# Encoder layer, first stage: the first tile's rows in two halves of the model dimension, every low weight part on VectorE

## The chip, the cores and the metric

The kernel runs on one core of one Trainium2 chip. The metric is the device time of one execution in microseconds (us). The engines are TensorE (PE in the rows, its weight loads PEld), VectorE (DVE), ScalarE (ACT), GpSimd (POOL) and SyncE (SP, which only issues transfers here). They run their own instruction lists in order and meet at semaphores.

## The reference

One layer of an encoder for two requests (1024 and 256 rows of 1024 numbers, all fp32): a modulated RMSNorm, one combined projection, two kinds of attention, an output projection, a second modulated RMSNorm with a mixture of experts, and a last norm. Only the head of it matters here:

```python
mod = jnp.dot(jax.nn.silu(c), w_ada) + b_ada          # six vectors of 1024 for each request
sh1, sc1, g1, sh2, sc2, g2 = jnp.split(mod, 6, axis=-1)
h = rmsnorm(x, ln1_g) * (1 + sc1) + sh1
proj = jnp.dot(h, w_in)                               # 1024 x 2304: q, k, v of group A, then q, k, v of group B
```

After that the rotary embedding goes over the q and k columns, and q and k of group B are normed first.

## The kernel before

The program is a row of stages, each closed by a barrier of all engines. The change lies in the first, `stage_projection` (lines 119 to 688). It does four things.

**The first two modulation vectors** (shift `sh1`, scale `sc1`) are needed before any row can be projected. `w_ada`'s first 2048 columns come in eight slices of 1 MB (line 264), two slices to each half vector of 512. PE first puts the bias into four banks `pp[0..3]` (line 642: four matmuls of one row, `pair` against the bias), then multiplies each slice by the silu of c (`vector_slice`, line 618). ACT copies a finished bank to SBUF (`keep_sum`, line 401), PE spreads request 0's row over the 128 partitions (`spread_vector`, line 629) and takes request 1's row apart (`other_vector`, line 632).

**The first tile** (128 rows, `t = 0`). `gained` = x * rstd * ln1_g is made early on DVE (line 540, which needs ln1_g loaded as 128 copies, line 268). When the scale is spread, DVE makes h = (1 + sc1) * gained + sh1 half by half (lines 551 and 555), PE transposes all of it (line 597, `h[:, k:D:KC]`, every eighth column), ACT takes a rounded high part and DVE the remainder as the low part (lines 386 and 468). After that DVE makes the modulated gain `a1` for all later tiles (line 568).

**The projection.** Ten tiles (`tiles`, `order`) by five column blocks of `w_in` (four of 512 columns, one of 256). A product is three matmuls: high by high, high by low weight, low by high weight (line 685), for each of eight parts k of the model dimension: 24 matmuls a block. `w_in` is split once, during tile 0, in 18 pieces of 128 x 1024 numbers (`PIECES`): ACT writes a piece's high part (`split_w`, line 396; a block's pieces behind the copy-out of the block two before), then its low part is subtracted (`split_low`, line 207). Of each of the first four blocks the fourth piece is subtracted on POOL, the rest on DVE, where each block's pieces stand just ahead of the DVE work on the block before: rotary work (`rope_a`, lines 481 to 485), norm of group B (`norm_b`) and `take_row` (which moves finished modulation rows out of PSUM).

**The other modulation vectors** run beside the tiles. After every second block PE does two `modulate` steps (line 610) on the next two loads of a two-buffer ring of weights. The place of block n of tile t in this sequence is its slot: slot 0 is (0,0), slot 1 (0,1), slot 3 (0,3), slot 4 (0,4). `modulate(0)` and `modulate(1)` stand behind slot 1, `modulate(2)` and `modulate(3)` behind slot 3.

The order of SP's list matters: `load_ring(0)` and `load_ring(1)` stand behind all of `w_in`; `load_ring(2)` and `load_ring(3)`, which PE wants behind slot 3, stand in SP's list behind the store of block (0,0), and that store waits for `staged[0]`, which `rope_a` of block (0,0) on DVE gives. The few lines, cut:

```python
for n in order(last):                    # SP, tile t
    slot = PLACE_OF[t, n]
    if slot % 2 and slot + 2 < NSLOT:
        load_ring(slot + 1)
        load_ring(slot + 2)
    ...
    sp.wait_ge(staged[n], t + 1)         # n = 0: rope_a of the block is done
    sp.dma_start(dst[...], rows).then_inc(stored[n], 16)
```

## Time and profile before

| | |
|---|---|
| median of 3 runs | 1652.41 us (1646.43 to 1657.32) |
| the profiled execution | 1652.98 us, of it 1651.2 us span |
| busy over the span | PE 1491.4 us (90%), DVE 1184.6 (72%), ACT 925.7 (56%), POOL 292.8 (18%) |
| matmuls of line 685 (the projection) | 1200, three groups of 152.0, 148.6 and 148.2 us |
| low weight parts of this stage (line 207) | 14 on DVE, 4 on POOL |

The first stage is the first fifth of the span. The timeline gives each instruction (or a run of like ones) with its start, its length, the engine, the line, what it writes and reads, and in brackets how long its engine had been idle and what ended that.
### The profile page before, as it was taken

The page shows a single profiled execution, that of the slowest core. Times are in us where ns is not written, and L with a number is a line of the kernel's source. Part 1 is how long each engine was busy: PE and PEld are TensorE (multiplying, and loading weights), DVE is VectorE, ACT ScalarE, POOL GpSimd, SP SyncE. Part 2 cuts the span into 40 slices and gives each one's busy share as a digit, 9 for nine tenths or more (in the row PEclk, how much of TensorE's full clock was granted, in tenths as well). Part 3 has the DMA queues.
Part 4 walks back from the last instruction along what each step waited for, and adds up shares of the span by engine and source line. Part 5 has one row for each costly group of instructions (what it writes and reads, how often), then busy time and mean ns, then how long its engine had stood idle before and what let it go on. Part 6 is the DMA issues. An engine that isn't in the chain of part 4 may idle for free. (4 is left out here: it accounts for less than half of the span.)

```text
span 1651.2 us, 24952 instructions
## 1 busy us (share of the span) xinstructions
PE 1491.4 (90%) x8126; PEld 1218.2 (74%) x8126; DVE 1184.6 (72%) x1935; ACT 925.7 (56%) x1418; POOL 292.8 (18%) x337
## 2 busy tenths in 40 slices
PE   7899999969988999997999539999999999999964
PEld 2678778759987787786888427888888888888731
DVE  2875666647765888796443458889989998998848
ACT  2412112168875877785222118887887888788721
POOL 1311101122111345432000011111111111110043
PEclk9899999979998999998999759999999999999987
DMA  9644464374754312112224466999999999999675
GB/s 350 235 153 158 133 202 154 112 229 92 174 119 118 143 59 91 59 53 62 98 93 152 153 229 224 399 405 405 405 405 399 407 403 407 401 410 398 258 254 217
DMA packets 177734, 380.59 MB, mean 230 GB/s; under 512 B 34046, under 2 KB 86638, under 8 KB 177652
## 3 DMA queue, kind: packets, MB, share of 16 engines
q1 hardware_dynamic: 164932, 333.90, 56.4%
q0 software_dynamic: 7680, 27.28, 4.5%
q10 hardware_dynamic: 5040, 18.35, 2.8%
q8 instruction: 47, 0.77, 0.2%
q14 instruction: 35, 0.29, 0.1%
HBM read 320.26 MB, written 59.23 MB: 230 GB/s over the span
## 5 line engine op out<-in xcount | busy, mean ns | idle before, releaser
L2243 DVE TENSOR_TENSOR exp_w_lo<-ahead_raw,exp_w_hi 128x1024 fp32r<-128x1024 f32 x376 | 438.1, 1220 | 52.0 <-ACT exp_w_hi L2179 47.7
L2179 ACT CAST exp_w_hi<-ahead_raw 128x1024 fp32r<-128x1024 f32 x376 | 367.8, 1050 | 51.5 <-PEq L1811 29.3
L685 PE MATMUL prj_pp<-prj_w_hi,prj_hT_hi 128*128 128x512 f32 (+1 forms) x400 | 152.0, 380 | 7.8 <-DVE prj_w_lo L207 7.8
L685 PE MATMUL prj_pp<-prj_w_lo,prj_hT_hi 128*128 128x512 f32 (+1 forms) x400 | 148.6, 371 | 0.0
L685 PE MATMUL prj_pp<-prj_w_hi,prj_hT_lo 128*128 128x512 f32 (+1 forms) x400 | 148.2, 370 | 0.0
L2140 POOL COPY exp_rows<-route_tokens 128x1 int32 (+1 forms) x30 | 34.3, 1143 | 443.9 <-PE exp_txp L2305 443.9
L2321 PE MATMUL exp_pa<-exp_w_hi,exp_xT_hi 128*128 128x512 f32 x256 | 104.5, 408 | 5.0 <-DVE exp_xT_lo L2247 5.0
L1372 DVE CUSTOM_DVE_ANT_0 gqa_s<-gqa_sc,gqa_zero 128x1024 f32<-128x1024 f32 (+1 forms) x80 | 83.8, 1059 | 32.8 <-PE gqa_sc L1480 26.6
L2321 PE MATMUL exp_pb<-exp_w_hi,exp_xT_hi 128*128 128x512 f32 x256 | 102.1, 399 | 3.8 <-DVE exp_w_lo L2243 3.8
L2321 PE MATMUL exp_pa<-exp_w_hi,exp_xT_lo 128*128 128x512 f32 x256 | 102.1, 399 | 0.0
L2321 PE MATMUL exp_pb<-exp_w_lo,exp_xT_hi 128*128 128x512 f32 x256 | 101.9, 398 | 0.0
L2321 PE MATMUL exp_pb<-exp_w_hi,exp_xT_lo 128*128 128x512 f32 x256 | 101.8, 398 | 0.0
L2321 PE MATMUL exp_pa<-exp_w_lo,exp_xT_hi 128*128 128x512 f32 x256 | 101.7, 397 | 0.0
L685 PEld LDWEIGHTS prj_pp<-prj_w_hi,prj_hT_hi 128*128 128x128 f32 x400 | 76.0, 190 | 32.1 <-issue 17.5
L996 DVE CUSTOM_DVE_ANT_0 dil_s<-dil_sc,ahead_raw 128x256 f32<-128x256 f32 x144 | 55.3, 422 | 61.0 <-PE dil_sc L1079 55.3
L437 ACT COPY prj_stage<-prj_pp 128x512 f32<-128x512 f32 (+1 forms) x40 | 21.3, 533 | 137.2 <-PE prj_pp L685 130.2
L1382 DVE TENSOR_TENSOR gqa_p_lo<-gqa_tp,gqa_p_hi 128x512 fp32r<-128x512 f32 x136 | 87.5, 684 | 4.4 <-ACT gqa_p_hi L1323 3.8
L1323 ACT CAST gqa_p_hi<-gqa_tp 128x512 fp32r<-128x512 f32 x136 | 73.4, 587 | 29.1 <-PE gqa_tp L1496 28.6
L685 PEld LDWEIGHTS prj_pp<-prj_w_hi,prj_hT_lo 128*128 128x128 f32 x400 | 76.0, 190 | 13.2
L2332 PE MATMUL exp_py<-exp_w_hi,exp_hT_hi 128*128 128x512 f32 x256 | 83.1, 405 | 2.1 <-DVE exp_hT_lo L2252 2.1
L685 PEld LDWEIGHTS prj_pp<-prj_w_lo,prj_hT_hi 128*128 128x128 f32 x400 | 76.0, 190 | 11.7
L1307 ACT ACTIVATE gqa_prob<-gqa_s,gqa_neg_max 128x1024 f32<-128x1024 f32 x64 | 74.3, 1160 | 13.7 <-DVE gqa_neg_max L1372 13.7
(343 smaller groups left out, 3528.2 us busy)
## 6 DMA issues: line engine op xcount, KB each, us to landing
ahead_raw<-in_w SPq DMA_DIRECT2D x376, 512.0 KB, 5.9
prj_ring<-in_w_ada SPq DMA_DIRECT2D x32, 512.0 KB, 5.1
y<-exp_y ACTq DMA_DIRECT2D x32, 512.0 KB, 7.1
prj_ring<-in_w_adaf SPq DMA_DIRECT2D x16, 512.0 KB, 4.9
y<-ahead_raw SPq DMA_DIRECT2D x5, 1536.0 KB, 10.2
plain_w_lo<-in_w_in SPq DMA_DIRECT2D x7, 1024.0 KB, 13.5
plain_w_hi<-in_w_ada SPq DMA_DIRECT2D x6, 1024.0 KB, 15.8
prj_x<-in_x_all SPq DMA_DIRECT2D x10, 512.0 KB, 4.2
```

The costliest lines, as they stand in the source:

```text
L437: act.copy(stage[:, PLACE[n]], pp[PLACE_OF[t, n] % 4][:, 0:hi - lo]).then_inc(copied[n], 1)
L685: mm = pe.matmul(pp[PLACE_OF[t, n] % 4][:, 0:hi - lo], a[:, b, k, :], w[:, k, lo:hi], start=(k == 0 and w is w_hi and a is hT_hi), stop=(k ...
L996: step = dve.tensor_tensor_reduce(s[:, n % 3, x, :], sc[n % 2][:, x * WIN:(x + 1) * WIN], counts[:, table, :], -SCALE, 3e38, ALU.add, ALU. ...
L1307: act.activation(prob[:, n % 2, :], s[:, n % 2, :], ACT.Exp, bias=neg_max[:, u % 2, hh:hh + 1], scale=-1.0, accum_out=den[:, u % 4, hh:hh ...
L1323: act.copy(*halves(p_hi, u, hh, half)).then_inc(hi_kept[half], 1)
L1372: step = dve.tensor_tensor_reduce(s[:, n % 2, c], sc[n % 2][:, c], zero[:].to_broadcast([P, w]), -SCALE, 3e38, ALU.add, ALU.min, neg_max[: ...
L1382: dve.tensor_tensor(lo, src, hi.bitcast(F32), ALU.subtract).then_inc(lo_kept[half], 1)
L2140: pool.tensor_copy(rows[:, b:b + 1], tokens[:, bass.ds(e, 1)]).then_inc(rows_ready, 1)
L2179: act.copy(w_hi[:, to, :], src).then_inc(hi_done, 1)
L2243: dve.tensor_tensor(w_lo[:, to, :], raw_at(e, c)[0], w_hi[:, to, :].bitcast(F32), ALU.subtract).then_inc(lo_done, 1)
L2321: mm = pe.matmul(out[:], a[:, b, k, :], w[:, to, r * FE:(r + 1) * FE], start=(k == 0 and w is w_hi and a is xT_hi), stop=(k == KC - 1 and ...
L2332: mm = pe.matmul(py[:, half * HALF:(half + 1) * HALF], a[:, k, :], w[:, to, half * HALF:(half + 1) * HALF], start=(k == 0 and w is w_hi an ...
```

## The change

Five things are altered, all in `stage_projection`.

- **Weights and columns.** Part k of the model dimension is now columns 128k to 128k+127 of h (it was every eighth column), so `w_in`'s rows are loaded as `(k p)` and a half of h fills four whole parts k.
- **Gain.** ln1_g is no longer loaded as 128 copies. One row of it comes by POOL's queue behind the two biases, PE spreads it with two matmuls, and two more matmuls add 1 to the scale's banks. DVE then multiplies the summed scale by the gain (`gain_sum`), so that one spread gives (1 + sc1) * ln1_g directly: `a1` is a copy of it on ACT. `gained` is x * rstd, on ACT. Request 1's rows are copied out on ACT.
- **First tile in halves.** h, its transposes, its high and its low part are made for columns 0 to 511 and then for 512 to 1023. The first transposes stand ahead of slice 7, the second four behind the sixth matmul of block (0,0).
- **Low parts.** All 18 are on DVE, and all stand ahead of any rotary work. `make_h(1)` stands behind the low parts of block 2, `split_lo(1)` behind those of block 4.
- **Loads.** x of tile 0 behind slice 3, the rotary tables of tile 0 later, x of tile 2 behind `gained`.

```diff
-    LOW_ON_POOL = [g for g, (n, k, _) in enumerate(PIECES) if n < 4 and k == 6]
-    LOW_ON_DVE = [g for g in range(len(PIECES)) if g not in LOW_ON_POOL]
@@ SP
-                if i == 1:
+                if i == 3:
                     load_x(0, 0)
-                    load_rope(0, 0)
-                    sp.dma_start(a1[:], ln1_g[:].unsqueeze(0).to_broadcast([P, D])).then_inc(gain_loaded, 16)
-            w_proj = w_in.rearrange("(p k) n -> p k n", k=KC)
+            w_proj = w_in.rearrange("(k p) n -> p k n", p=P)
@@ POOL
+            pool.dma_start(gain_row, ln1_g.rearrange("(o k n) -> o k n", o=1, n=HALF)).then_inc(gain_loaded, 16)
-            split_low(pool, LOW_ON_POOL[0], w_lo_pool)
-                if t == 0:
-                    for g in LOW_ON_POOL[1:]:
-                        split_low(pool, g, w_lo_pool)
@@ ACT
+            keep_gain(0, 1)
+            keep_gain(1, 2)
+            act.wait_ge(cT_ready, 1)
+            keep_sum(0)
+            keep_shift(0)
+            keep_sum(1)
+            keep_shift(1)
             square(0, 0, 0)
...
+            act.activation(gained, x[:, 0, :], ACT.Copy, scale=rstd[:, 0:1]).then_inc(gained_ready, 1)
+            keep_other(0)
+            keep_other(1)
+            split_w(0)
+            split_hi_first(0)
+            split_w(1)
+            keep_gain(0, 5)
+            keep_gain(1, 6)
+            split_hi_first(1)
+            split_w(2)
+            split_w(3)
+            keep_other(2)
+            keep_other(3)
@@ DVE
+            def gain_sum(i):
+                dve.wait_ge(slice_used, 2 * i + 2)
+                dve.tensor_tensor(summed[i], pp[i][:], halves(a1[:])[i - 2], ALU.mult).then_inc(summed_kept, 1)
+            gain_sum(2)
+            first_half(0)
+            gain_sum(3)
+            split_low(0, 0, 2)
+            split_lo_first(0)
+            first_half(1)
+            split_low(0, 2, 4)
+            split_lo_first(1)
+            split_low(0, 4)
+            split_low(1)
+            split_low(2)
+            make_h(1, 1, 0, 0)
+            split_low(3)
+            split_low(4)
+            split_lo(1, 1)
             def body(t, b, u, s_next, last):
-                if not last:
+                if t and not last:
                     make_h(t + 1, 1 - b, u + b, s_next)
                 for n in order(last):
-                    if t == 0:
-                        for g in LOW_ON_DVE:
-                            if PIECES[g][0] == n + 1:
-                                split_low(dve, g, w_lo_dve)
@@ PE
+            for half in range(2):
+                pe.matmul(pm[half][:], ones, gain_row[:, half, :], start=True, stop=True).then_inc(spread_ready, 1)
             for i in range(4):
                 pe.matmul(pp[i][0:32, :], pair[:], bias[i // 2][:, i % 2, :], start=True, stop=False)
+            for i in range(2, 4):
+                pe.matmul(pp[i][0:32, :], pair[:], ones_row, start=False, stop=False)
...
             vector_slice(0)
             vector_slice(1)
+            spread_vector(0)
             vector_slice(2)
             vector_slice(3)
-            spread_vector(0)
             spread_vector(1)
             other_vector(0)
             other_vector(1)
             vector_slice(4)
             vector_slice(5)
+            spread_vector(2)
             vector_slice(6)
-            spread_vector(2)
+            transposes_first(0)
             vector_slice(7)
             spread_vector(3)
-            transposes(0)
             other_vector(2)
             other_vector(3)
```

PE's list at its opening, before (`prj_pair` rows are the biases, `prj_ring` and `plain_hT_hi` hold slices 0 and 1):

```order
L637 MATMUL prj_pm<-prj_ident,prj_sh 128x2 x7
L642 MATMUL prj_pp<-plain_w_hi,prj_pair 32x512 [waits prj_first_bias,prj_pair_made]
L642 MATMUL prj_pp<-plain_w_hi,prj_pair 32x512 x3
L618 MATMUL prj_pp<-prj_ring,prj_cT 32x512 [waits prj_slice_loaded0,prj_spread_made,prj_cT_copied]
L618 MATMUL prj_pp<-prj_ring,prj_cT 32x512 x3
```

And the same place of the changed kernel:

```order
L668 MATMUL prj_pm<-prj_ident,prj_sh 128x2 x7
L675 MATMUL prj_pm<-plain_w_hi,prj_t 128x512 [waits prj_gain_loaded,prj_cT_copied,prj_first_bias,prj_pair_made]
L675 MATMUL prj_pm<-plain_w_hi,prj_t 128x512
L677 MATMUL prj_pp<-plain_w_hi,prj_pair 32x512 x4
L679 MATMUL prj_pp<-plain_w_hi,prj_pair 32x512 x2
L643 MATMUL prj_pp<-prj_ring,prj_cT 32x512 [waits prj_slice_loaded0,prj_spread_made]
```

Four one-row matmuls ahead of the first slice became eight, and the first of them waits for one more transfer.

DVE's list from `make_h(1)` on, before (line 207 are low parts, 481 to 485 rotary work of block (0,0)):

```order
L461 SCALAR_TENSOR_TENSOR prj_h<-prj_x,prj_rstd,prj_a 128x1024 [waits prj_a1_made,prj_rstd_ready,prj_mods_loaded]
L464 TENSOR_TENSOR prj_h<-prj_h,prj_sh 128x1024 [waits prj_h_mul]
L207 TENSOR_TENSOR prj_w_lo<-plain_w_lo,prj_w_hi 128x2x512 [waits prj_w_hi_ready] x3
L481 TENSOR_TENSOR prj_t<-prj_stage,prj_rope 128x128 [waits prj_rope_loaded0,prj_staged4,prj_copied0]
L482 TENSOR_TENSOR prj_t<-prj_stage,prj_rope 128x8x8
L483 TENSOR_TENSOR prj_t<-prj_stage,prj_rope 128x8x8
L485 TENSOR_TENSOR prj_stage<-prj_t 128x8x16 [waits prj_dve_own]
L207 TENSOR_TENSOR prj_w_lo<-plain_w_lo,prj_w_hi 128x2x512 [waits prj_w_hi_ready] x3
```

The changed kernel's list from the second half of the first tile's low part to the same rotary work (line 559 are low parts, 490 is `split_lo(1)`):

```order
L578 TENSOR_TENSOR prj_hT_lo<-prj_tp,prj_hT_hi 128x512 [waits prj_first_hi]
L559 TENSOR_TENSOR prj_w_lo<-plain_w_lo,prj_w_hi 128x2x512 [waits prj_w_hi_ready] x10
L483 SCALAR_TENSOR_TENSOR prj_h<-prj_x,prj_rstd,prj_a 128x1024 [waits prj_sh1_kept,prj_a1_made,prj_rstd_ready]
L486 TENSOR_TENSOR prj_h<-prj_h,prj_sh 128x1024 [waits prj_h_mul]
L559 TENSOR_TENSOR prj_w_lo<-plain_w_lo,prj_w_hi 128x2x512 [waits prj_w_hi_ready] x4
L559 TENSOR_TENSOR prj_w_lo<-plain_w_lo,prj_w_hi 128x4x256 [waits prj_w_hi_ready] x2
L490 TENSOR_TENSOR prj_hT_lo<-prj_tp,prj_hT_hi 128x1024 [waits prj_hi_ready]
L503 TENSOR_TENSOR prj_t<-prj_stage,prj_rope 128x128 [waits prj_staged4,prj_rope_loaded0,prj_copied0,prj_mods_loaded]
```

The rotary work of block (0,0), which stood behind three low parts of block 1, now stands behind all low parts of all blocks and behind `split_lo(1)`, which needs the transposes that PE does after block (0,2). SP's list around `load_ring(2)` is the same in both.

## Rows read from the trace of the kernel before

**Rows 1.** Windows: PE, PEld, DVE, ACT, POOL busy, PEclk, DMA share, GB/s.
```profile
13.40:57.20 43.80, 30.83 (x122) 12.16 (x121) 24.56 (x20) 17.76 (x23) 11.14 (x10) 0.86 1.05 380
100.00:310.00 210.00, 210.00 (x1236) 167.49 (x1235) 133.05 (x310) 40.74 (x80) 26.01 (x44) 1.00 0.49 159
```
**Rows 2.** Timeline, opening of PE and POOL: start, length, engine, line, instruction.
```profile
1.35 1.31 POOL L330 DMA_DIRECT2D plain_w_hi<-in_b_ada  x2 [0.85 <-POOLq L2621]
7.94 7.00 PE L642 MATMUL prj_pp<-plain_w_hi,prj_pair 1*32 1x512 f32 x8 [2.91 <-DMA plain_w_hi<-in_b_ada]
14.88 1.94 PE L618 MATMUL prj_pp<-prj_ring,prj_cT 128*32 128x512 f32 x8
16.58 1.75 PE L618 MATMUL prj_pp<-plain_hT_hi,prj_cT 128*32 128x512 f32 x8
```
**Rows 3.** Line 642: matmul duration ns min/median/max, first and last start.
```profile
L642 PE MATMUL prj_pp<-plain_w_hi,prj_pair x8: 1027/1056/1056, 7.9 to 13.9; 1*32 1x512 f32 x8
```
**Rows 4.** Timeline, from the last slice to the first tile's transposes.
```profile
30.76 1.07 PE L618 MATMUL prj_pp<-plain_w_hi,prj_cT 128*32 128x512 f32 x8 [0.60 <-DMA plain_w_hi<-in_w_ada]
...
31.89 0.59 ACT L401 COPY prj_sq<-prj_pp 128x512 f32<-128x512 f32 x1 [4.79 <-PE prj_pp L618]
...
32.53 0.30 PEld L629 LDWEIGHTS prj_pm<-prj_sq,prj_t 128*128 128x128 f32 x2 [1.61 <-ACT prj_sq L401]
...
33.69 0.69 DVE L551 SCALAR_TENSOR_TENSOR prj_h<-prj_pm,plain_hT_lo 128x512 f32<-128x512 f32 x1 [1.97 <-PE prj_pm L629]
...
34.42 0.69 DVE L555 TENSOR_TENSOR prj_h<-prj_h,prj_sh 128x512 f32<-128x512 f32 x1
...
35.16 1.57 PEld L597 LDWEIGHTS prj_tp<-prj_ident,prj_h 128*128 128x128 f32 x8 [2.34 <-DVE prj_h L555]
```
**Rows 5.** Timeline, blocks of tile 0 and the split of the weights.
```profile
39.57 0.50 PE L685 MATMUL prj_pp<-prj_w_hi,prj_hT_hi 128*128 128x512 f32 x1
...
51.73 5.65 DVE L207 TENSOR_TENSOR prj_w_lo<-plain_w_lo,prj_w_hi 128x1024 fp32r<-128x1024 f32 x3
...
53.09 0.77 PE L685 MATMUL prj_pp<-prj_w_hi,prj_hT_hi 128*128 128x512 f32 x1 [7.28 <-DVE prj_w_lo L207]
...
58.10 3.49 DVE L207 TENSOR_TENSOR prj_w_lo<-plain_w_lo,prj_w_hi 128x1024 fp32r<-128x1024 f32 x3
...
62.43 3.89 ACT L396 CAST prj_w_hi<-plain_w_lo 128x1024 fp32r<-128x1024 f32 x4
...
62.84 0.50 PE L685 MATMUL prj_pp<-prj_w_hi,prj_hT_hi 128*128 128x512 f32 x1
...
68.46 1.04 PE L597 MATMUL prj_tp<-prj_ident,prj_h 128*128 128x128 f32 x8
```
**Rows 6.** Timeline, rotary work, ring loads and modulate steps of tile 0.
```profile
61.84 1.07 PE L610 MATMUL prj_pm<-prj_ring,prj_cT 128*32 128x256 f32 x16
...
62.54 0.93 SPq L235 DMA_DIRECT2D prj_ring<-in_w_ada  x2
62.57 0.29 DVE L481 TENSOR_TENSOR prj_t<-prj_stage,prj_rope 128x128 f32<-128x128 f32 x1 [0.97 <-ACT prj_stage L437]
...
63.17 0.29 DVE L485 TENSOR_TENSOR prj_stage<-prj_t 128x128 f32<-128x128 f32 x1
...
74.90 1.07 PE L610 MATMUL prj_pm<-prj_ring,prj_cT 128*32 128x256 f32 x16
```
**Rows 7.** First two ring loads: their issue on SP.
```profile
45.42 6.61 SPq L235 DMA_DIRECT2D prj_ring<-in_w_ada  x2
```
**Rows 8.** Issues to landing, median us: ring load 0; ring loads 2 and 3.
```profile
prj_ring<-in_w_ada SPq DMA_DIRECT2D x1, 512.0 KB, 13.3
...
prj_ring<-in_w_ada SPq DMA_DIRECT2D x2, 512.0 KB, 4.3
```
**Rows 9.** Windows of PE alone: busy, PEclk, DMA share, GB/s.
```profile
49.00:53.00 4.00, 0.00 (x0) 0.50 1.06 381
...
58.60:62.00 3.40, 3.40 (x18) 0.95 0.45 175
```

More of the change, by code:

```diff
@@ L201, in piece, with halves @@
             return slice(k, k + w), slice(*BLOCKS[n])
-        def split_low(eng, g, made):
-            ks, cols = piece(g)
-            eng.wait_ge(w_hi_ready, g + 1)
-            eng.tensor_tensor(w_lo[:, ks, cols], raw[:, ks, cols], w_hi[:, ks, cols].bitcast(F32), ALU.subtract).then_inc(made, 1)
+        def halves(z):
+            return [z[:, i * HALF:(i + 1) * HALF] for i in range(2)]
         def tiles(eng, body):
@@ L546, in _ @@
-            dve.wait_ge(gained_ready, 1)
-            dve.wait_ge(ss_ready, 1)
-            for half in range(2):
-                to = halves(h[:])[half]
-                dve.wait_ge(spread_ready, 3 + half)
-                dve.scalar_tensor_tensor(out=to, in0=pm[half][:], scalar=1.0, in1=halves(gained)[half], op0=ALU.add, op1=ALU.mult
-                                         ).then_inc(first_mul, 1)
-                dve.wait_ge(first_mul, half + 1)
-                dve.wait_ge(sh1_kept, half + 1)
-                step = dve.tensor_tensor(to, to, halves(sh1[:])[half], ALU.add)
@@ L556, in _ @@
-            step.then_inc(h_ready, 1)
-            for g in LOW_ON_DVE[:2]:
-                split_low(dve, g, w_lo_dve)
-            split_lo(0, 0)
-            split_low(dve, LOW_ON_DVE[2], w_lo_dve)
-            for half in range(2):
-                dve.wait_ge(other_ready, 3 + half)
-                dve.scalar_tensor_tensor(out=rows1[2 + half], in0=pp[2 + half][0:1, :], scalar=1.0, in1=halves(a1[0:1])[half],
-                                         op0=ALU.add, op1=ALU.mult).then_inc(other_kept, 1)
@@ L565, in _ @@
-            dve.wait_ge(other_kept, 4)
-            for half in range(2):
-                g = halves(a1[:])[half]
-                dve.scalar_tensor_tensor(out=g, in0=pm[half][:], scalar=1.0, in1=g, op0=ALU.add, op1=ALU.mult).then_inc(a1_made, 1)
+            gain_sum(2)
+            dve.wait_ge(gained_ready, 1)
+            first_half(0)
[5 more added lines that the diff above has]
+            split_lo_first(1)
@@ L583, in body @@
                         (norm_b if n >= 3 else rope_a)(t, b, u, n, last)
-                    elif not last:
+                    elif t and not last:
                         split_lo(t + 1, 1 - b)
```

116 lines of the change are left out of this document (70 added, 46 removed).

## The prediction

> **What bounds the kernel now.** I read the windows of the first stage first. From 100 to 310 us PE is busy in all of it (210.00 of 210.00) at full clock [rows 1]: from tile 1 on the stage runs at PE's pace, so a microsecond that PE gains or loses in tile 0 stays to the end. The change touches tile 0 alone. Then I went down the timeline to where PE waits in tile 0. Four stretches matter. (a) The opening: PE starts its biases at 7.94 and its first slice at 14.88 [rows 2]. (b) The slices arrive one by one; the last multiply starts at 30.76 behind its transfer [rows 4]. (c) From the last slice a chain of ACT, PE and DVE leads to the first transposes at 35.16 and the first projection matmul at 39.57 [rows 4, 5]. (d) Behind block (0,0) PE idles 7.28 us for a low part; the clock granted is 0.50 in that stretch, and 0.95 only from 58.6 to 62 [rows 5, 9]. Behind slot 3, at 74.90, the modulate steps run without a wait: their ring loads were issued at 62.54 [rows 6]. So there is something to win in (b) to (d), and 12 us of slack in front of 74.90 that the change may eat.
>
> **The opening.** Before, four one-row matmuls took 14.88 - 7.94 = 6.94 us, 1.735 each: all of their records are 1027 to 1056 ns [rows 3], and those of the last slice come eight in 1.07 us where those of the first took 1.94 [rows 2, 4]. That is the lower of the two clock levels, though PE had been working without a break for seven microseconds; the first two slices at 1.70 each are low as well. The changed kernel has eight such matmuls, and they wait for one transfer more, issued some 0.65 us behind the others (two issues take 1.31 [rows 2]); I let PE start at 8.9, an estimate. 8.9 + 8 x 1.735 = 22.8 for the first slice, 7.9 later than before.
>
> A rule speaks otherwise here. The Trainium skill, TensorE: Matmul & The Clock Gate, Part 1, says that the array starts at half clock and that sustained matmul activity releases it. By that, eight in a row would be released on the way and the sum would come out some 2 us lower (rival one). Rows 3 show four in a row that were not released, so the row decides.
>
> **From the slices to the first projection matmul.** Prices: a slice is 0.87 at full clock (eight records in 1.07, pipelined) and 1.70 low; a spread's weights are loaded 0.9 after a slice's last issue, with ACT's copy of 0.59 between; DVE starts 1.16 behind that load; DVE takes 0.72 and 0.69 for a half of h [rows 4]. `gain_sum` is not in the trace; I take DVE's 0.69 of like shape, 1.0 with both hand-overs. A spread occupies PE about 0.95, an `other` matmul 0.87, at full clock. I let slices 0 and 1 and the first spread be low, as before. Then: slices 0, 1 done 26.2; wait 0.9 and spread 28.8; slices 2, 3 30.5; wait, spread 32.4; two others 34.15; slices 4, 5 35.9; `gain_sum` 36.9; spread 37.85; slice 6 38.7; wait for the first half of h 39.6; four transposes (half of 1.04 [rows 5]) 40.15; slice 7 41.0; `gain_sum` 42.0; spread 42.95; two others 44.7. The transfers no longer bind: the last slice landed near 30.7 before and comes earlier now, since 512 KB of gain copies are gone (1.35 us at 380 GB/s [rows 1]). ACT's added work (`gained` 1.06 like any pass of 1024, request 1's rows 0.59 each) lies beside PE's slices. First projection matmul: **44.7, against 39.57**: 5.1 us later. The aim of the halves, h's second half behind the first, is met, but PE's own list has become the limit.
>
> **Blocks (0,0) to (0,3).** A block is (68.46 - 62.84) = 5.6, a piece of six matmuls 1.4; ACT's high parts come every 0.97, DVE's low parts every 1.16 [rows 5]. All on DVE: 18 x 1.16 = 20.9 against 14 before. In exchange DVE is no longer held up: three low parts took 5.65 beside a POOL one and 3.49 without [rows 5], so about 2 us for each of the four POOL parts returns. DVE now feeds a piece faster than PE eats it, and PE waits only at two seams. In block (0,0): the second half's high part (ACT, 0.59), low part (DVE, 0.69) and one weight part stand in a row behind the transposes, PE idles 1.35. At block (0,1): ACT has two copies of request 1's rows, the square of x and one high part to do first, DVE one low part, PE idles 1.75. So (0,0) ends 44.7 + 5.6 + 0.55 + 1.35 = 52.2, (0,1) 59.6. Ring loads 0 and 1: the first was issued at 45.42 and landed 13.3 later [rows 7, 8], the second 1.35 behind it, 60.1; both move forward by 1.35 at least: in time, with 0.9 to spare. Modulate 1.05, (0,2) 66.25, transposes 67.3, (0,3) **72.9; before, this place was 74.90**. The 7.28 us wait and its low clock are gone and pay for the opening.
>
> **The wait that takes its place.** `modulate(2)` needs ring load 2. On SP that load stands behind the store of block (0,0), the store waits for its rotary work, and on DVE this now stands behind all low parts and `split_lo(1)`. Counting from the end of (0,2) at 66.25: the transposes and ACT's copies of values and high part, 68.65; two high parts of block 4 on ACT 70.6; two low parts 72.0; `split_lo(1)` 1.2, 73.2; rotary work 0.9 (62.57 to 63.46 [rows 6]) 74.1; the store's issue and two load issues 0.36 + 0.9; the loads take 4.3 at the median of the pair [rows 8], the first less, the second more: 78.3 and 79.9. Before, they were issued at 62.54. PE is there at 72.9, idles 5.4 us, then again for the second load, and leaves `modulate(3)` at 80.9. Block (0,4) started at 75.97 before (74.90 + 1.07). That is **+5.0 at full clock**. The idle time is like the one of (d), and there the clock fell and stayed low until 5.9 us after PE resumed at 53.09 [rows 5, 9]; half of that on (0,4) and the steps ahead of it costs 1 to 2 us more. Queued behind PE's wait is tile 1, whose data has long been ready. DVE uses the time for the work it put off (two rotary blocks, a row, two norms, `make_h(2)`, some 16 us) and is done with it before (1,2) ends, so nothing further is late.
>
> **At no price.** The new order of `w_in`'s rows moves the same bytes in the same runs of 2 KB; no row shows it. If its transfers were slower, the ring loads behind them would be late first, after 0.9 us. If they were faster, nothing would gain. Transposes of side-by-side columns: eight take 1.04 [rows 5]; if they took half, nine tiles would give 4.7 us back, the bound on that side; I take nothing, since such rows show weight loads of the usual length.
>
> **Sum.** +7.9 (opening) - 2.8 (slices to first matmul, less waiting for transfers) - 7.1 (blocks 0 to 3) gives -2.0 at slot 3; +7.0 there for the ring loads, +1.0 to 1.5 for the clock: **+6**. Against the profiled execution 1652.98 this is 1659; that execution lies 0.6 above the median of 1652.41, so I say 1658.5. This kernel can hardly be measured to better than 1%, 16.5 us (its three runs lie 11 us apart), and the forecast is well inside: no change that can be told, with the sign on the slow side.
>
> **Rivals.** *Full clock in the opening* (the skill's rule above). As a mechanism here: the eight matmuls end at 18.9 and the first projection matmul is at about 39. But `modulate(0)` and `(1)` then stand at 54 and wait for ring loads 0 and 1 (57 to 58.8), and the ring wait behind slot 3 stays: +2 to +5, about 1656. Against it: rows 3. *The ring wait costs little.* If the rotary work of (0,0) were done by 68 in place of 74.1, ring loads 2 and 3 would be there when PE is, and the -2 at slot 3 would be kept: 1651. It needs DVE five or six us ahead of my count; against it stands that `split_lo(1)` alone, with the transposes and ACT's part ahead of it, comes 4 us behind (0,2). *The low clock lasts.* PE's stretches between 22.8 and 44.7 are broken by seven waits; if the clock were not raised before the blocks start, slices, spreads and others would cost about 12 us more, and some of it would return as waits saved: 1668 to 1672. It decides if more than two thirds of that stretch is low. For it: PE's fall to 0.50 after idling [rows 9]. Against: before, the second slice already took less than the first (1.75 and 1.94 [rows 2]), and the last 1.07.
>
> **Chances.** The forecast 0.58, full clock in the opening 0.12, ring wait short 0.14, low clock lasting 0.10, none of it to be seen (1653) 0.06. The range takes in the first rival, the second and the near half of the third: 1650 to 1667. Faster by over 1% (below 1636) would need more than all the waits of tile 0: 0.02. Slower by over 1% (above 1669): half of the third rival and a little, 0.06. Within 1%: 0.92.
>
> **What would show it.** Opening: eight one-row matmuls of about 1056 ns, the first slice at 22 to 23. First projection matmul at 43 to 46. No wait for low parts longer than 2 us. The transposes of tile 1 near 66 (68.46 before). A wait of PE for a ring transfer behind slot 3 of 4 to 7 us with its clock at 0.50 after it, and a load issued near 74. Tile 2's transposes 5 to 7 us later than before, and the distance constant after that. The prediction is wrong if the first slice comes before 20, if the ring loads are issued before 70, or if the lag shrinks in tiles 1 to 9.

## The result, and the profile after

The changed kernel takes 1659.61 us (median of 20 runs, 1656.04 to 1663.29), the kernel before 1652.28 in as many runs beside it: ratio 1.0051, 95% interval 1.0041 to 1.0060. It is slower by 7.3 us, within 1%, near the forecast of 1658.5. The prediction called this no change that can be told; with 20 runs of each it can be told, since the interval lies wholly above 1. Its profiled execution took 1661.94 us, with a span of 1659.4.

The timeline of the changed kernel, PE and the store of block (0,0) with its neighbour on SP, cut, in the columns of [rows 2]:

```profile
8.41 3.75 PE L675 MATMUL prj_pm<-plain_w_hi,prj_t 1*128 1x512 f32 x4 [2.87 <-DMA plain_w_hi<-in_ln_g]
12.08 7.03 PE L677 MATMUL prj_pp<-plain_w_hi,prj_pair 1*32 1x512 f32 x8
18.91 3.62 PE L679 MATMUL prj_pp<-plain_w_hi,prj_pair 1*32 1x512 f32 x4
22.46 1.94 PE L643 MATMUL prj_pp<-prj_ring,prj_cT 128*32 128x512 f32 x8
...
44.07 0.50 PE L722 MATMUL prj_pp<-prj_w_hi,prj_hT_hi 128*128 128x512 f32 x1
...
49.14 0.47 PE L722 MATMUL prj_pp<-prj_w_hi,prj_hT_hi 128*128 128x512 f32 x1 [1.58 <-DVE prj_w_lo L559]
...
53.02 0.47 PE L722 MATMUL prj_pp<-prj_w_hi,prj_hT_hi 128*128 128x512 f32 x1 [0.90 <-DVE prj_w_lo L559]
...
58.67 1.07 PE L635 MATMUL prj_pm<-prj_ring,prj_cT 128*32 128x256 f32 x16
65.30 1.04 PE L622 MATMUL prj_tp<-prj_ident,prj_h 128*128 128x128 f32 x8
...
72.74 0.36 SPq L314 DMA_DIRECT2D q<-prj_stage  x1
73.15 1.03 SPq L233 DMA_DIRECT2D prj_ring<-in_w_ada  x2
...
78.21 1.08 PE L635 MATMUL prj_pm<-prj_ring,prj_cT 128*32 128x256 f32 x8 [6.43 <-DMA prj_ring<-in_w_ada]
79.56 1.08 PE L635 MATMUL prj_pm<-prj_ring,prj_cT 128*32 128x256 f32 x8 [0.27 <-DMA prj_ring<-in_w_ada]
```

The first four rows are the opening: eight one-row matmuls, sixteen records, from 8.41 to the first slice at 22.46; before, it came at 14.88 [rows 2]. At 49.14 and 53.02 stand the two short waits that are left of the 7.28 us for a low part [rows 5]; tile 1's transposes come at 65.30, 3.2 earlier than the 68.46 of [rows 5]. At 73.15 the two ring loads are issued right behind the store that waited for the rotary work (62.54 before [rows 6]), and at 78.21 PE has idled 6.43 us for the first of them; before, this place was passed at 74.90 without a wait [rows 6]. Before, it was not the store that held these loads but their buffers: the store had gone at 58.21, and `modulate(0)`, which reads the first buffer, ran at 61.84 [rows 6].

```profile
58.21 0.36 SPq L317 DMA_DIRECT2D q<-prj_stage  x1
```

The windows of the changed kernel, in the columns of [rows 1]:

```profile
100.00:310.00 210.00, 210.00 (x1229) 166.63 (x1228) 132.23 (x307) 40.88 (x80) 24.10 (x42) 1.00 0.48 156
74.50:84.70 10.20, 6.22 (x35) 4.53 (x36) 7.77 (x16) 0.00 (x0) 1.85 (x2) 0.50 0.84 272
```

From 100 to 310 us PE is as full as before [rows 1]. The second row holds the wait and what follows: the granted clock is 0.50, the 1.2 GHz level. Tile 2's transposes start at 102.98 (96.50 before), tile 3's at 132.20 (126.24), and the distance, 6.48 at tile 2, stays at 5.96 to 5.98 from tile 3 up to the last tile (304.04 and 298.06). In these two executions the stage is 6.0 us late, as the sum said. Their spans differ by 8.2 us (the medians by 7.3); the other 2.2 lie behind the last tile's transposes, where the change touches nothing, and their cause stays open.

### The profile page after: what moved, and what is told of

It is laid out like the page before. It is cut to its first block and busy times, and to the rows that moved or that the text cites. A ratio compares the mean times of both kernels' runs of the same rounds, so it can differ in the third digit from the quotient of the medians.

```text
span 1659.4 us, 24981 instructions
## 1 busy us (share of the span) xinstructions
PE 1501.4 (90%) x8134; PEld 1221.2 (74%) x8134; DVE 1177.6 (71%) x1935; ACT 929.2 (56%) x1425; POOL 285.2 (17%) x336
```

## The experiments

Each row gives the median, that of the kernel before beside it, their ratio, and from one profiled execution the start of the first projection matmul and of the transposes of tiles 1, 2 and 3. From tile 3 on the distance to before stays, within 0.3 us to the last tile but in two kernels (e7_row_order and e13_low_rings), so the last column is read as the stage's gain or loss. A median differs from that by -3 to +4 us, through later stages and from execution to execution, so for less than that the columns of the stage decide. These come from one execution each: e7_row_order, in which PE's list is that of before but for the columns that it transposes, stands 2.3 us off at tile 3, so a difference of that size is not read without its cause in the rows.

| kernel | us | before | ratio (95%) | first | tile 1 | tile 2 | tile 3 |
|---|---|---|---|---|---|---|---|
| before | | | | 39.57 | 68.46 | 96.50 | 126.24 |
| changed | 1659.61 | 1652.28 | 1.0051 (1.0041-1.0060) | 44.07 | 65.30 | 102.98 | 132.20 |
| e5_long_opening | 1655.56 | 1650.35 | 1.0032 (1.0015-1.0050) | 44.25 | 74.89 | 102.93 | 132.17 |
| e3_no_ones | 1658.29 | 1650.49 | 1.0040 (1.0025-1.0056) | 42.24 | 63.91 | 100.79 | 130.01 |
| e9_warm | 1656.78 | 1650.35 | 1.0043 (1.0026-1.0060) | 43.87 | 65.10 | 102.30 | 131.52 |
| e12_low_alone | 1663.64 | 1652.23 | 1.0079 (1.0063-1.0095) | 38.44 | 66.22 | 104.12 | 133.40 |
| e6_pool_low | 1661.74 | 1650.35 | 1.0075 (1.0047-1.0103) | 43.93 | 67.94 | 105.44 | 134.66 |
| e2_rotary_early | 1651.29 | 1650.49 | 1.0003 (0.9991-1.0014) | 45.95 | 67.14 | 95.38 | 125.98 |
| e4_fill | 1653.33 | 1650.49 | 1.0022 (1.0006-1.0038) | 46.01 | 67.22 | 102.80 | 132.02 |
| e1_rings_first | 1654.53 | 1650.49 | 1.0027 (1.0015-1.0040) | 44.35 | 65.61 | 93.65 | 126.94 |
| e11_rings_2to7 | 1648.80 | 1651.60 | 0.9980 (0.9967-0.9994) | 44.03 | 65.25 | 93.30 | 122.53 |
| e7_row_order | 1651.92 | 1650.35 | 1.0006 (0.9989-1.0024) | 37.91 | 66.68 | 94.72 | 123.96 |
| e10_all | 1644.26 | 1652.23 | 0.9955 (0.9941-0.9968) | 40.25 | 61.48 | 89.52 | 118.76 |
| e13_low_rings | 1641.80 | 1651.60 | 0.9939 (0.9915-0.9963) | 38.03 | 57.95 | 85.99 | 115.22 |

### The opening: longer before, shorter after

The kernel before with four one-row matmuls more:

```diff
+            for i in range(4):
+                pe.matmul(pp[i][0:32, :], pair[:], bias[i // 2][:, i % 2, :], start=True, stop=True)
             for i in range(4):
                 pe.matmul(pp[i][0:32, :], pair[:], bias[i // 2][:, i % 2, :], start=True, stop=False)
```

> The kernel before, with four more one-row matmuls in the opening (the bias matmuls once ahead of themselves; the real ones start the sum anew, so nothing else changes). It measures the first term of the sum by itself. Theory (the prediction's step): each one-row matmul takes 1.735 us at the low clock, so the first slice starts at 21.8 instead of 14.88; the slices lay behind their transfers for a part of that, so the first transposes come some 3.5 later (38.7), and the same shift stands at the second transposes (72) and after; total +3 to +4. Rival 1 (the transfers hide it): first transposes at 35.2 to 36, total +0 to +1. Rival 2 (nothing is hidden): first transposes at 42, total +7. Rival 3 (the clock is raised by longer unbroken work): the later of the one-row matmuls take half as long, and the first slice starts before 20.

The first step of `make_h(1)` in the kernel before, then PE, VectorE and POOL in this one:

```profile
47.23 1.28 DVE L461 SCALAR_TENSOR_TENSOR prj_h<-prj_x,prj_rstd,prj_a 128x1024 f32<-128x1024 f32 x1 [1.97 <-POOL prj_rstd L350]
```
```profile
44.25 0.50 PE L687 MATMUL prj_pp<-prj_w_hi,prj_hT_hi 128*128 128x512 f32 x1 [0.61 <-DVE prj_hT_lo L468]
...
51.82 2.34 POOL L207 TENSOR_TENSOR prj_w_lo<-plain_w_lo,prj_w_hi 128x1024 fp32r<-128x1024 f32 x1
51.94 3.31 DVE L461 SCALAR_TENSOR_TENSOR prj_h<-prj_x,prj_rstd,prj_a 128x1024 f32<-128x1024 f32 x1 [1.98 <-POOL prj_rstd L350]
...
59.81 0.77 PE L687 MATMUL prj_pp<-prj_w_hi,prj_hT_hi 128*128 128x512 f32 x1 [9.27 <-DVE prj_w_lo L207]
```

The first slice starts at 22.52, as late as in the changed kernel, and the first projection matmul comes 4.7 later than before: of the 7.6 by which the first slice is late 3.0 are hidden, not half. The stage ends 5.9 later, more than expected, since PE's wait for a low part grows from 7.28 to 9.27: the first step of `make_h(1)`, which took 1.28 us, takes 3.31 beside a low part on POOL. No ring load is waited for. So the opening alone, put into the kernel before, loses as much as the changed kernel does, but by another way: that the two sums agree is chance.

The changed kernel without the two matmuls that add 1 to the scale's banks (each of four parts adds 0.25 in the multiply on VectorE instead):

```diff
-                dve.tensor_tensor(summed[i], pp[i][:], halves(a1[:])[i - 2], ALU.mult).then_inc(summed_kept, 1)
+                dve.scalar_tensor_tensor(out=summed[i], in0=pp[i][:], scalar=0.25, in1=halves(a1[:])[i - 2], op0=ALU.add, op1=ALU.mult
+                                         ).then_inc(summed_kept, 1)
...
-            for i in range(2, 4):
-                pe.matmul(pp[i][0:32, :], pair[:], ones_row, start=False, stop=False)
```

> The changed kernel without the two matmuls that add 1 to the scale: VectorE adds it (0.25 to each of the four partial rows) in the multiply with the gain. PE's opening has six one-row matmuls in place of eight. My theory: the first slice comes 3.4 us earlier, near 19.0, the first projection matmul near 40.6; but behind slot 1 PE then waits for ring load 1, landing at 57.6, so only about 1.6 us reach the end: 1658 us (1657 to 1659), with the wait behind slot 3 as it was. Rival (the whole opening passes through): 1656.2.

Tiles 1 to 3 come 1.4 to 2.2 earlier than in the changed kernel, and the wait of 6.39 behind slot 3 is still there, as expected. Behind slot 1 PE now waits 0.30 for ring load 1: what there was to spare is used up. The first projection matmul is where the theory fell short: the first slice comes 3.5 earlier (18.93), as said, but that matmul at 42.24 only 1.8 earlier, not at 40.6. The granted clock rises no sooner, at 26.89 (26.69 in the changed kernel), so more of the slices run at the low level.

Four matmuls on all 128 rows ahead of the one-row ones, in the changed kernel:

```diff
             mm.then_inc(cT_ready, 1)
+            for i in range(4):
+                pe.matmul(pp[i][:], ident[:], values[:].rearrange("p h d -> p (h d)")[:, 0:512], start=True, stop=True)
             pe.wait_ge(pair_made, 2)
```

> The changed kernel, with four matmuls on all 128 rows and columns, 512 wide, float32, put right ahead of the one-row matmuls of the opening (their sums are overwritten). They tell whether the low clock of the opening belongs to the one-row matmuls or to the start of the program. They take some 6.8 us at the low level, and PE idles in that stretch anyway until 8.4 if they start at 4 to 5. Theory: one-row matmuls do not raise the clock and full ones do, so with the full ones ahead the granted clock is raised sooner (before 18 instead of 26.7), records of the later one-row matmuls or of the first slices fall to half, and the first transposes come 1 to 5 us sooner than 38.74. Rival (the clock comes up at a time of its own, whatever PE does): raised at 26 to 31 as in the other runs of the changed kernel, one-row records at 1056 ns throughout, and the opening is later by what the four take behind 8.4, up to 3 us.

Timeline of PE in its opening, and two windows of it:

```profile
5.46 5.19 PE L671 MATMUL prj_pp<-prj_values,prj_ident 128*128 128x512 f32 x8
10.58 1.98 PE L677 MATMUL prj_pm<-plain_w_hi,prj_t 1*128 1x512 f32 x4
12.49 4.27 PE L679 MATMUL prj_pp<-plain_w_hi,prj_pair 1*32 1x512 f32 x8
16.56 3.62 PE L681 MATMUL prj_pp<-plain_w_hi,prj_pair 1*32 1x512 f32 x4
20.11 1.94 PE L643 MATMUL prj_pp<-prj_ring,prj_cT 128*32 128x512 f32 x8
```
```profile
10.58:15.10 4.52, 4.52 (x12) 1.33 (x12) 0.00 (x0) 1.17 (x2) 0.00 (x0) 1.00 1.05 398
15.70:24.40 8.70, 8.05 (x22) 1.28 (x20) 0.00 (x0) 0.53 (x1) 0.00 (x0) 0.50 1.05 387
```

The first four one-row records take 1.98 us where they took 3.75, and the granted clock is 1.00 (its log begins at 8.49 in this execution); then it falls to 0.50, at 15.32, within an unbroken row of one-row matmuls and stays there beyond the first slices. So the rival, a clock that comes up at 26 to 31 us whatever PE does, is out: with the four full matmuls ahead it was up by 8.49, and it fell while PE did one-row matmuls without a break. The first slice comes 2.35 earlier, but the clock is raised again only at 28.97 (26.69 in the changed kernel), the next slices and spreads are slow, and the first transposes stand at 38.54 against 38.74: the gain of 1 to 5 us that the theory added was given back.

### The low parts, alone and back on POOL

The kernel before with all low parts on VectorE, in the changed kernel's order, ahead of VectorE's loop over the tiles:

```diff
-    LOW_ON_POOL = [g for g, (n, k, _) in enumerate(PIECES) if n < 4 and k == 6]
+    LOW_ON_POOL = []
...
+            for g in LOW_ON_DVE[4:12]:
+                split_low(dve, g, w_lo_dve)
+            make_h(1, 1, 0, 0)
+            for g in LOW_ON_DVE[12:]:
+                split_low(dve, g, w_lo_dve)
+            split_lo(1, 1)
```

> The kernel before, with one part of the change alone: all low parts on VectorE, in the changed kernel's order (those of blocks 1 and 2, h of tile 1, those of blocks 3 and 4, the low half of tile 1's columns, then the rotary work). Opening, halves and row order are those of before. Theory: PE's wait of 7.28 for a low part falls to 2 or 3, and the transposes of tile 1 come at 61 to 64 instead of 68.46; but the rotary work of (0,0) now stands behind block 4's low parts, whose casts stand behind those transposes, so it comes about 6.5 behind them and the ring loads another 6; PE is behind slot 3 about 6.5 after the transposes and waits some 6 there. The transposes of tile 2 come at 96 to 98 (96.50 before): the gain is taken back in full, total within 1.5 of before, and the loss of the changed kernel is then that of its opening alone. Rival (the gain of the low parts is kept): wait behind slot 3 under 2, transposes of tile 2 at 90 to 92, total 4 to 6 lower than before.

Timeline of PE:

```profile
45.16 0.47 PE L684 MATMUL prj_pp<-prj_w_hi,prj_hT_hi 128*128 128x512 f32 x1 [0.98 <-DVE prj_w_lo L207]
...
57.71 1.08 PE L609 MATMUL prj_pm<-prj_ring,prj_cT 128*32 128x256 f32 x8 [6.85 <-DMA prj_ring<-in_w_ada]
...
66.22 1.05 PE L596 MATMUL prj_tp<-prj_ident,prj_h 128*128 128x128 f32 x8
...
79.06 1.08 PE L609 MATMUL prj_pm<-prj_ring,prj_cT 128*32 128x256 f32 x8 [6.31 <-DMA prj_ring<-in_w_ada]
81.18 1.08 PE L609 MATMUL prj_pm<-prj_ring,prj_cT 128*32 128x256 f32 x8 [1.03 <-DMA prj_ring<-in_w_ada]
```

Both theories missed a wait. The low parts hold PE no longer (0.98), but PE is then behind slot 1 at 51 and waits 6.85 us for ring load 0, and again 6.31 and 1.03 behind slot 3. The transposes of tile 1 come at 66.22, not 61 to 64, and the stage ends 7.2 late instead of level. So the low parts alone lose 7.2 and the opening alone 5.9, and both together lose 6.0, no more: with the long opening the wait behind slot 1 is gone (no wait at 58.67 in the changed kernel), and tile 1 comes no later for it, at 65.30. Its median lies 11.4 above before, 4 more than the stage shows: the profiled execution took 1652.28 at a mean granted clock of 0.949, the four others 1661.66 to 1665.80 at 0.941 to 0.943. What sets the clock of the later stages stays open.

The changed kernel with the last low part of blocks 0 to 3 on POOL again (cut):

```diff
+        LOW_ON_POOL = [g for g, (n, k, _) in enumerate(PIECES) if n < 4 and k == 6]
...
+            low_of(pool, LOW_ON_POOL[0], w_lo_pool)
...
+                    for g in LOW_ON_POOL[1:]:
+                        low_of(pool, g, w_lo_pool)
```

> The changed kernel, with the last low part of blocks 0 to 3 (four of 13) put back on POOL; the rest stays. It takes apart what the move of the low parts to VectorE did. Theory: on VectorE a low part costs 1.16 us, so VectorE's list is up to 4.6 shorter, but POOL's parts stretch VectorE's own rows while both run; PE's wait inside block (0,1) comes back at 2 to 7 us, the transposes of tile 1 at 66 to 69 instead of 65.3, and the rotary work of (0,0), with the ring loads behind it, at 70 to 73 instead of 72.7; the wait behind slot 3 falls by what PE lost, and tile 2's transposes stay within 1.5 of 103: total within 2 of the changed kernel. Rival (the list of VectorE was the whole cause): rotary of (0,0) at 68, wait behind slot 3 1 to 2, tile 2's transposes at 98 to 99, total 4 lower than the changed kernel.

VectorE's groups from 44 to 75 us, first of the changed kernel, then of this one (busy us, mean ns, idle before), and a low part of POOL in this one's timeline with the addition that VectorE does beside it:

```profile
L559 DVE TENSOR_TENSOR prj_w_lo<-plain_w_lo,prj_w_hi 128x1024 fp32r<-128x1024 f32 x17 | 19.7, 1221 | 2.4 <-ACT prj_w_hi L392 2.4
```
```profile
L210 DVE TENSOR_TENSOR prj_w_lo<-plain_w_lo,prj_w_hi 128x1024 fp32r<-128x1024 f32 x13 | 19.3, 1530 | 3.7 <-ACT prj_w_hi L404 3.7
L498 DVE TENSOR_TENSOR prj_h<-prj_h,prj_sh 128x1024 f32<-128x1024 f32 x1 | 3.3, 3294 | 0.0
```
```profile
64.01 2.80 POOL L210 TENSOR_TENSOR prj_w_lo<-plain_w_lo,prj_w_hi 128x1024 fp32r<-128x1024 f32 x1 [2.87 <-ACT prj_w_hi L404]
64.59 3.29 DVE L498 TENSOR_TENSOR prj_h<-prj_h,prj_sh 128x1024 f32<-128x1024 f32 x1
```

Thirteen parts take VectorE as long as seventeen did, and an addition of `make_h` takes 3.3 us instead of 1.2: it ends 1.1 us behind POOL's part, as if it had begun only there. POOL's help is paid for in full. PE's wait inside block (0,1) comes back at only 0.64 us, not at 2 to 7, but `make_h(1)` is late, tile 1's transposes wait 1.29 us for it, and tiles 2 and 3 come 2.5 later than in the changed kernel: more than the 1.5 of the theory, and far from the rival's gain. The Trainium skill, SBUF — State Buffer, section "SBUF: two separate sides", calls the ports that the two engines share an exclusive lock, held for a whole instruction; these rows agree.

### The ring loads

The rotary work of (0,0) ahead of block 3's low parts on VectorE, in the changed kernel:

```diff
+            rope_a(0, 0, 0, 0, False)
             split_low(3)
             split_low(4)
-                    if n != 2:
+                    if n != 2 and (t or n):
```

> The changed kernel, with the rotary work of block (0,0) alone put ahead of the low parts of block 3 on VectorE; SyncE's list stays. My theory: the store of (0,0) can go near 64, ring loads 2 and 3 land near 70, in time for slot 3 at 71.7; the wait is gone and the low parts of block 3, 0.9 us later, are still in time. Ring loads 4 and 5 still stand behind the first row taken out, so a wait of 0.5 to 1.5 us may show behind slot 5. 1652 us (1650 to 1654). Rival (the order on VectorE doesn't matter, only that on SyncE): 1659.

As expected: ring loads 2 and 3 are issued at 66.39, no wait is left behind slot 3, and tile 2 comes 7.6 earlier than in the changed kernel, though PE was 1.9 later out of the opening (its clock was raised at 30.63, not 26.69). The short wait stands behind slot 7, not slot 5: 0.34 and 0.77 for ring loads 6 and 7. The total is level with before.

The wait kept, but PE given 28 matmuls to do in it (their sums are overwritten):

```diff
+                    if PLACE_OF[t, n] == 3:
+                        pe.wait_ge(bank_read[0], 2)
+                        for k in range(28):
+                            pe.matmul(pp[0][:], hT_hi[:, 0, k % KC, :], w_hi[:, k % KC, 0:512], start=True, stop=True)
```

> The changed kernel with 28 more matmuls (6.4 us, into a bank that block (0,4) overwrites) between block (0,3) and the modulate steps of slot 3, where PE waits. The wait for the transfers stays what it is. My theory: the clock stays at full level, block (0,4) takes 2.7 us in place of 4.9, so about 2 us less: 1657.5 (1656.5 to 1658.5). Rival (the low clock there costs nothing, since the rest waits anyway): 1659.6.

Window and timeline of PE in this kernel:

```profile
74.50:86.00 11.50, 10.58 (x69) 8.28 (x68) 8.92 (x22) 0.97 (x4) 1.85 (x2) 1.00 0.80 254
```
```profile
80.27 0.64 PE L635 MATMUL prj_pm<-prj_ring,prj_cT 128*32 128x256 f32 x8 [0.19 <-DMA prj_ring<-in_w_ada]
81.64 0.64 PE L635 MATMUL prj_pm<-prj_ring,prj_cT 128*32 128x256 f32 x8 [0.73 <-DMA prj_ring<-in_w_ada]
```

The clock stays at 1.00 through the wait, and the eight records of a modulate step take 0.64 instead of 1.08. From tile 1's transposes to tile 2's it is 35.58 us instead of 37.68: 2.1 are the price of the low clock, where the prediction said 1.0 to 1.5. The stage ends no earlier, since PE was 1.9 later out of the opening; the median fell below the range given, which the stage (132.02 against 132.20) does not account for.

Ring loads 2 to 5 ahead of tile 0's stores on SP (first diff), then 6 and 7 too (second):

```diff
+                if t == 0:
+                    for i in range(2, 6):
+                        load_ring(i)
...
-                    if slot % 2 and slot + 2 < NSLOT:
+                    if slot % 2 and slot >= 5 and slot + 2 < NSLOT:
```
```diff
-                    if slot % 2 and slot >= 5 and slot + 2 < NSLOT:
+                    if slot % 2 and slot >= 7 and slot + 2 < NSLOT:
...
                     if n == 4:
+                        if t == 0:
+                            load_ring(6)
+                            load_ring(7)
                         sp.wait_ge(staged[4], t + 2)
```

> The changed kernel, with ring loads 2 to 5 moved on SyncE's list to stand ahead of the stores of tile 0; nothing else. My theory (PE's wait behind slot 3 comes from these loads standing behind the store of block (0,0), and that behind all low parts): the wait of 6.4 us is gone, the loads land near 65, block (0,4) starts near 73 in place of 80.6, PE's clock is not lowered there, tile 1's lag against before turns from +6 into about -2.5; 1651 us (1649 to 1653). Rival (the lag comes from the longer opening and would show anyway): 1659, PE meets another wait within tile 0 or 1 and the transposes of tile 2 stay near 103.

> The changed kernel with ring loads 2 to 5 ahead of tile 0's stores and ring loads 6 and 7 ahead of its last store; its opening of eight one-row matmuls stays. It tells the price of the waits for ring loads from that of the opening. Theory: transposes of tile 1 at 65 to 67 as in the changed kernel, no wait of PE behind slots 3 and 7, transposes of tile 2 at 93 to 95 and of tile 3 at 122 to 124.5, so the stage ends 2 to 4 earlier than before; total 1648 to 1650. Rival (another list is the next bound, as behind slot 7 when only loads 2 to 5 were moved): transposes of tile 3 at 126 or later, total 1651 to 1655.

SP in tile 0 and SP and PE behind slot 7, with loads 2 to 5 moved:

```profile
59.68 13.98 SPq L233 DMA_DIRECT2D prj_ring<-in_w_ada  x4
...
89.20 0.32 SPq L307 DMA_DIRECT2D k<-prj_stage  x1
...
90.99 0.98 SPq L233 DMA_DIRECT2D prj_ring<-in_w_ada  x2
```
```profile
96.13 0.64 PE L638 MATMUL prj_pm<-prj_ring,prj_cT 128*32 128x256 f32 x8 [1.45 <-DMA prj_ring<-in_w_ada]
97.54 0.76 PE L638 MATMUL prj_pm<-prj_ring,prj_cT 128*32 128x256 f32 x8 [0.77 <-DMA prj_ring<-in_w_ada]
```

The first of the two missed its 1651. The loads go from 59.68 on, as soon as `modulate(0)` has read its buffer, and tile 2 comes at 93.65, 9.3 earlier than in the changed kernel, but then PE waits for ring loads 6 and 7, which stand behind the store of block (0,4), at 89.20: that store waits for VectorE's norm work, put off to the end of its list. The granted clock is 0.50 from 97.93 to 101.34, and tile 3 is at 126.94. With those two loads moved as well, tile 3 comes at 122.53, no wait over 0.25 us for a ring load is left up to there, and the kernel with its long opening is 2.8 us faster than before. The waits for ring loads, with the low clock behind them, are worth 132.20 - 122.53 = 9.7 us.

### The row order

The kernel before with the changed kernel's order of `w_in`'s rows and columns of h:

```diff
-            w_proj = w_in.rearrange("(p k) n -> p k n", k=KC)
+            w_proj = w_in.rearrange("(k p) n -> p k n", p=P)
...
-                    mm = pe.transpose(tp[:, k * P:(k + 1) * P], h[:, k:D:KC], ident[:])
+                    mm = pe.transpose(tp[:, k * P:(k + 1) * P], h[:, k * P:(k + 1) * P], ident[:])
```

> The kernel before, with only the row order of the projection's weights changed (rows k times 128 plus p, in place of p times 8 plus k) and contiguous slices of h in the transposes. It measures two edits that the prediction put at no price. Theory: transposes 1.04 to 1.05 us for eight as before, weight transfers land as before, all starts of transposes within 0.5 of the kernel before, ratio 1.000. Rival 1 (strided columns of h slowed the transposes' weight load): 0.2 to 0.5 us less per tile, 2 to 5 us less in all. Rival 2 (transfers of 2 KB rows in place of 16 KB blocks land otherwise): first projection blocks wait for weights, +1 to +3.

No difference that can be told; eight transposes take 1.04 as before. Its tile 1 came 1.8 earlier than in the profile of before, beyond the 0.5 expected, but from tile 1 to tile 2 it is 28.04 in both, so no transposes are quicker. In this execution the clock did not fall at 35.08, where it was 0.50 for 3.41 us in the profile of before; of the 2.3 us at tile 3, 1.1 are left at the last tile.

### Two versions that beat both

The loads of both diffs above, ring loads 0 and 1 issued two weight loads earlier, no matmuls for the 1, and the gain's two behind request 1's second pair, in the changed kernel (diff of the opening):

```diff
-            for half in range(2):
-                pe.matmul(pm[half][:], ones, gain_row[:, half, :], start=True, stop=True).then_inc(spread_ready, 1)
...
             other_vector(1)
+            pe.wait_ge(gain_loaded, 16)
+            for half in range(2):
+                pe.wait_ge(sh1_kept, half + 1)
+                pe.matmul(pm[half][:], ones, gain_row[:, half, :], start=True, stop=True).then_inc(spread_ready, 1)
             vector_slice(4)
```

> The changed kernel, with what the runs so far point to put right: no one-row matmuls for the gain's 1, the gain's two spread matmuls behind the second pair of request 1's sums (so four one-row matmuls stand in the opening, as before), ring loads 0 and 1 issued two weight loads earlier, ring loads 2 to 5 ahead of tile 0's stores on SP, and ring loads 6 and 7 ahead of the last store of tile 0. Theory: the first slice starts near 15, PE gets the first tile's first matmul at 37 to 40, the transposes of tile 1 come at 60 to 63 (68.46 before), no wait of PE behind slots 3, 5 and 7 over 1; tile 2's transposes at 88 to 91, 5 to 8 earlier than before, and the stage ends as much earlier; total 1643 to 1646. Rival (another list is next: VectorE's work on tile 0, or the copies out of PSUM): the transposes of tile 1 come as early, but those of tiles 2 and 3 come at most 3 earlier than before, total 1648 to 1651.

And the same moves of ring loads with the low parts on VectorE, but with the opening, the whole rows of the first tile and the row order of before (cut: the move of ring loads 0 and 1):

```diff
+                if i == 6:
+                    sp.wait_ge(slice_used, 1)
+                    for j in range(NR):
+                        load_ring(j)
```

> The kernel before with the low parts on VectorE in the changed kernel's order, ring loads 0 and 1 issued two weight loads earlier and ring loads 2 to 7 ahead of tile 0's stores; the opening, the whole rows of the first tile and the row order are those of before. It tells what the halves of the first tile are worth: the same ring order with the halves and a short opening gave 1644.26 and tile 1's transposes at 61.48. Theory: the first projection matmul comes at 38 to 39.6, as before, no wait behind slots 1, 3 and 7, transposes of tile 1 at 58.5 to 61, of tile 2 at 86.5 to 89, 8 to 10 earlier than before; total 1641 to 1644: the halves bring nothing. Rival (the halves are worth their work): transposes of tile 1 at 62 or later, total 1646 to 1650.

Timeline of PE in the second:

```profile
45.71 0.47 PE L691 MATMUL prj_pp<-prj_w_hi,prj_hT_hi 128*128 128x512 f32 x1 [1.91 <-DVE prj_w_lo L207]
...
51.33 1.07 PE L616 MATMUL prj_pm<-prj_ring,prj_cT 128*32 128x256 f32 x16
57.95 1.05 PE L603 MATMUL prj_tp<-prj_ident,prj_h 128*128 128x128 f32 x8
64.39 1.07 PE L616 MATMUL prj_pm<-prj_ring,prj_cT 128*32 128x256 f32 x16
```

Both totals came as expected. In the second, one wait of 1.91 us is left in tile 0, and tile 3 is 11.0 ahead of before; 9.1 are left at the last tile, since ring loads are late again at 260 us, by 0.88 and 0.78. Without the halves its first projection matmul comes at 38.03, with them at 40.25, and from there to tile 1's transposes it is 19.9 us without and 21.2 with them: the halves of the first tile bring nothing here. What they cost is not shown, since the two kernels also differ in the gain's path and in when their clock rose (18.08 and 22.83 us). The gain of the change lies in the low parts, once the loads that PE then asks for are early too; the ring loads moved early without the low parts were not tried, but in the kernel before PE waits for none of them by more than 0.28 us in tiles 0 and 1.

## Why the prediction was right

- **The opening** was right: sixteen records of 1.06 us and more, first slice at 22.46 (22.8 predicted), the granted clock at 1.00 only from 26.69. The rival of a full clock in the opening fell. With it fell the plain reading of the rule on sustained activity (the Trainium skill, TensorE: Matmul & The Clock Gate, Part 1): the clock was not raised in 14 us of one-row matmuls without a break, and was up by 8.49 with four matmuls on all 128 rows ahead of them. The rival of a lasting low clock fell as well, since the log reads 1.00 from 26.69 until the wait behind slot 3.
- **Slices to the first projection matmul**: 44.07 against 44.7. That the transfers no longer bind holds: five waits of 0.58 to 0.83 us for ACT and DVE are left there, and none for a transfer. The kernel before with the long opening gets there at 44.25 without any halves.
- **Blocks (0,0) to (0,3)**: idles of 1.58 and 0.90 against 1.35 and 1.75, slot 3 reached at 71.8 against 72.9. VectorE freed from POOL is shown by the run with parts back on POOL.
- **Ring loads 0 and 1 in time** is shown, with about 1.5 us to spare where 0.9 was said: 0.30 of wait when PE came 1.8 earlier, 6.85 when it came 7.8 earlier.
- **The wait behind slot 3**: 6.43 against 5.4, loads issued at 73.15 where 74 was said, (0,4) started at 80.57 against 80.9. Its cause, the rotary work behind all low parts, is shown: moving that work or the loads takes the wait away. Its low clock costs 2.1, not 1.0 to 1.5. The rival of a short ring wait fell: the rotary work was done at 72.7, not by 68.
- **"Nothing further is late"** held for the changed kernel only because PE was late. With PE on time, VectorE's deferred norm work holds ring loads 6 and 7 and costs up to 2.2 us of waiting and a low clock. The step counted when VectorE would be done, but not which stores and loads stand behind its last item on SP.
- **The sum** of +6 was met at the stage's end (+5.96 at tile 3). That it was met to a tenth is luck: slot 3 was reached 3.1 earlier than before, not 2.0, and the ring loads took back 7.8, not 7.0 (block (0,4) at 80.57, 75.91 before). The sign that was to count against it, a lag that shrinks, showed once, by 0.5 between tiles 2 and 3, and then no more.
- **The terms of the sum** are no independent prices. The opening alone loses 5.9, the low parts alone 7.2, both 6.0. Alone, the opening meets no late ring load: it loses 4.7 up to the first projection matmul and the rest at a longer wait for a low part, which the changed kernel does not have. The low parts alone bring PE to ring loads 0 and 1 too early and to 2 and 3 before they are there. In the changed kernel the long opening only fills the time of the first of these two waits; the whole loss stands at the second. With loads 2 to 7 moved as well (e11_rings_2to7) the kernel gains 3.7 in spite of its opening.

## What to carry to other kernels

When an engine is made earlier, list every transfer that it will then ask for, find what stands ahead of each in its queue, and move those loads first; here that was worth more than the change itself. A load that waits for nothing new should not stand in a queue behind a store that waits for another engine's list. Test the parts of a change each alone: here two parts each lost six to seven us, both together no more, and only with the loads moved did the good one show its 9 to 11.

## What the runs showed of the hardware

- The clock was not raised in the 14.05 us of one-row matmuls from 8.41 to 22.46. In the run with four matmuls on all 128 rows and columns ahead it was up by 8.49 and fell at 15.32, while PE did one-row matmuls and did not idle (1.98 us for four records at 1.00, then 3.62 for four at 0.50).
- The moment at which the clock rises in the opening differs among kernels that are alike up to there: 25.47, 25.60, 26.25, 26.69, 30.63 and 30.93 us. Between 25.60 and 30.93 tile 1's transposes move by 2.0 us.
- A wait of 6.43 us cost 2.1 us more through the low clock after it; filling it with matmuls gave that back.
- An addition on VectorE that ran beside a low part on POOL took 3.29 us instead of 1.23, and four low parts moved to POOL saved VectorE nothing (19.3 us for 13, 19.7 for 17).
- The executions of one kernel lie up to 13.5 us apart (the low parts alone); the longer ones tend to have the lower mean granted clock over the whole run (there, 1652.28 at 0.949 and 1665.80 at 0.941).
